# A decoder layer on 8 cores: cache copies in 4 KB elements from ScalarE's queue, three key tiles, a merge summed by TensorE, and paired last slices

## What was changed

The copies are cut into elements of two rows (4 KB), even and odd pairs apart, and issued from ScalarE's program behind its own work, at other places of the lists: 12 more during attention, fewer between slices 0 and 5 (every 7th step in place of every 4th), the rest in the last slice. The prompt merge multiplies all three groups on VectorE into bfloat16 over the float32 rows; TensorE turns and adds them with matmuls against the identity; ScalarE empties the bank and GpSimd spreads the columns. Cached keys get a third tile, and the steps of the samples are spread over 8 gate blocks a batch in place of 7. In the MLP, slices 6 and 7 sum in one bank before VectorE adds them. At the start, GpSimd holds back the loads behind block 0's input and first weights. The layout of some tiles is shifted to fit.

```diff
-        KTc.append(ar.alloc(BF16, 2, 1664))
+        KTc += [ar.alloc(BF16, 2, 1664) for _ in range(2)]
...
-                bt, j = (k - 2) // 7, (k - 2) % 7
+                bt, j = (k - 2) // 8, (k - 2) % 8
...
-                if bt < 4 and j in (0, 1, 3, 5):
+                if bt < 4 and j in (0, 2, 4, 6):
...
-                FM += [("d", 6, tt), ("d", 7, tt)]
+                FM.append(("d", 7, tt))
...
+        def by_pairs(a):
+            return a.rearrange("(a j r) c -> j a r c", j=2, r=2)
...
-                    COPIES.append((kvs_o[g][n, r0:r0 + nr, :], caches[g][n, 8 + r0:8 + r0 + nr, :]))
+                    COPIES.append((by_pairs(kvs_o[g][n, r0:r0 + nr, :]), by_pairs(caches[g][n, 8 + r0:8 + r0 + nr, :])))
+        CP = {}
+        for U in range(2, 21):
+            CP["O", U, 1] = 4 if U < 6 else 1 if U < 9 else 2
+        for x in SEQ[SEQ.index(("yw",)):]:
+            if x[0] == "cB" and x[2] < 4:
+                CP[x] = 1
+        for x in (("g", 7, 0), ("g", 7, 2), ("g", 7, 4)):
+            CP[x] = 1
+        for k in range(4, NT, 2):
+            CP["wo", k] = 1
...
+        for x, j in FMIX:
+            if j % 7 == 0:
+                CP[x] = 1
+        for tt in range(13):
+            CP["d", 7, tt] = 1
+        cp_left = list(COPIES)
+
+        def act_copies(x):
+            for _ in range(CP.get(x, 0)):
+                if cp_left:
+                    o, i = cp_left.pop(0)
+                    act.dma_start(out=o, in_=i).then_inc(S["d_cpy"], 16)
...
                 for s in range(4):
-                    m = pe.transpose(pbf[...], yat[:, 4 * c + s, 128 * hc:128 * hc + 128], identb)
-            m.then_inc(S["mm"], 1)
+                    for g in range(3):
+                        m = pe.matmul(ps[B.bank(key)][:, 128 * s:128 * s + 128], merged(g)[:, 4 * c + s, 128 * hc:128 * hc + 128], identb, start=(g == 0), stop=(g == 2))
+                m.then_inc(S["mm"], 1)
...
+                    parts = (6, 7) if G == 7 else (G,)
...
+                        for P, fi in itertools.product(parts, range(4)):
+                            m = pe.matmul(ps[B.bank(key)][:, :], hid[P % 2][bi][:, fi, ...], wdn_t[P % 2][:, fi, ...],
+                                          start=(P == parts[0] and fi == 0), stop=(P == G and fi == 3))
...
-            dve.tensor_tensor(u2, u2, w2, ALU.mult).then_inc(S["ys"], 1)
-            dve.tensor_tensor(u2, u2, u0, ALU.add).then_inc(S["ys"], 1)
-            dve.tensor_tensor(yat[...], u2, u1, ALU.add).then_inc(S["yat"], 1)
+            for g in range(3):
+                u, w = weighted(g, c)
+                dve.tensor_tensor(merged(g)[...], u, w, ALU.mult).then_inc(S["ys"], 1)
...
+            pool.wait_ge(S["d_xm0"], 16)
             pool.dma_start(out=xqT, in_=xqt.rearrange("p (k n) -> p k n", k=KC)).then_inc(S["d_xq"], 16)
...
-            for bi in range(1, NB):
-                pool_xm(bi)
-            pool_w(2)
-            pool_xp(0)
-            pool_xp(1)
+            pool_xm(1)
...
+                    pool.tensor_copy(yaT[...], ytmp[c % 2]).then_inc(S["yat"], 1)
...
-                if x[0] == "ss" and x[1] + 2 < NSEQ:
+                if x[0] == "ss" and x[1] + 3 < NSEQ:
                     pool.wait_ge(S["mm"], B.end(x))
-                    pool_kt(x[1] + 2)
+                    pool_kt(x[1] + 3)
...
-            for x, j in FMIX:
-                if j % 4 == 0:
-                    copy_at(B.end(x if x[0] == "u" else x + (1,)))
-            while left:
-                copy_at(B.end(("u", 7, 0, 0)))
```

More of the change, by code:

```diff
@@ L171, in build_program @@
                      "vo1 qb0 qbd sx smx spa spd ep yae "
-                     "d_smk d_kt0 d_kt1 d_vc0 d_vc1 d_vc2 d_vc3 d_wcv0 d_wcv1 d_stc d_cst "
+                     "d_smk d_kt0 d_kt1 d_kt2 d_vc0 d_vc1 d_vc2 d_vc3 d_wcv0 d_wcv1 d_stc d_cst "
                      "hs us uu c0 cv bs yc cst "
@@ L248, in build_program @@
         wts2 = ar.alloc(F32, 2, 16, 4)
-        yat = ar.alloc(BF16, 16, 256)
-        KTc.append(ar.alloc(BF16, 2, 1664))
-        ar.free(Ug[0], Ug[1], wts, wtd, wts2, yat)
+        ytmp = [ar.alloc(BF16, 2, 4, 128) for _ in range(2)]
+        KTc += [ar.alloc(BF16, 2, 1664) for _ in range(2)]
+        ar.free(Ug[0], Ug[1], wts, wtd, wts2, *ytmp)
         Vc = [ar.alloc(BF16, 13, 258) for _ in range(4)]
@@ L270, in build_program @@
         hid = [[mixB[bi][:, 4 * par:4 * par + 4, :] for bi in range(NB)] for par in range(2)]
+        Wo = ar.alloc(BF16, KC, D)
         lnt = ar.alloc(F32, 2, D)
@@ L273, in build_program @@
         wup_t, wdn_t = [ar.alloc(BF16, KC, 512)], [ar.alloc(BF16, 4, D)]
-        Wo = ar.alloc(BF16, KC, D)
         xf = [ar.alloc(F32, D) for _ in range(3)]
@@ L428, in build_program @@
             elif x[0] == "ya":
-                B.add(x, pbank(), "yae2", x[1] + 1)
+                for hc in range(2):
+                    k = 2 * x[1] + hc
+                    B.add(x + (hc,), k % 4, "yae2", k + 1)
         TAB = list(TABN)
@@ L445, in build_program @@
                     GS.append(("pv", bt - 1))
-                if bt < 4 and j in (0, 1, 3, 5):
-                    GS.append(("ss", 4 * bt + (0, 1, 3, 5).index(j)))
-                if bt < 4 and j == 6:
+                if bt < 4 and j in (0, 2, 4, 6):
+                    GS.append(("ss", 4 * bt + j // 2))
+                if bt < 4 and j == 7:
                     GS.append(("tp", bt))
@@ L716, in pe_merge @@
             c = x[1]
-            pe.wait_ge(S["yat"], c + 1)
-            bank_free(x)
-            pbf = ps[B.bank(x)].bitcast(BF16)
+            pe.wait_ge(S["ys"], 3 * c + 3)
             for hc in range(2):
+                key = x + (hc,)
+                bank_free(key)
                 for s in range(4):
-                    m = pe.transpose(pbf[:, 512 * hc + 128 * s:512 * hc + 128 * s + 128], yat[:, 4 * c + s, 128 * hc:128 * hc + 128], identb)
-            m.then_inc(S["mm"], 1)
+                    for g in range(3):
+                        m = pe.matmul(ps[B.bank(key)][:, 128 * s:128 * s + 128], merged(g)[:, 4 * c + s, 128 * hc:128 * hc + 128], identb, start=(g == 0), stop=(g == 2))
+                m.then_inc(S["mm"], 1)
         def pe_sample_scores(n):
@@ L737, in pe_sample_scores @@
             rw = slice(32 * nl, 32 * nl + 32)
-            kt = KTc[n % 2]
-            pe.wait_ge(S["d_kt%d" % (n % 2)], 16 * (n // 2 + 1))
+            kt = KTc[n % 3]
+            pe.wait_ge(S["d_kt%d" % (n % 3)], 16 * (n // 3 + 1))
             for hf in range(2):
@@ L824, in pe_gates @@
                             pe.wait_ge(S["d_wao"], 16)
-                            pe.wait_ge(S["yae2"], 4)
+                            pe.wait_ge(S["yat"], 4)
                         bank_free(key)
@@ L870, in pe_out @@
                         pe.wait_ge(S["d_wdn%d" % (G % 2)], 16 * (G // 2 + 1))
-                    for name, done in HID[G, bi].items():
-                        pe.wait_ge(S[name], done)
+                    if G == 7 and tt == 0:
+                        pe.wait_ge(S["d_wdn0"], 64)
+                    parts = (6, 7) if G == 7 else (G,)
+                    for P in parts:
+                        for name, done in HID[P, bi].items():
+                            pe.wait_ge(S[name], done)
                     for hf in range(2):
@@ L875, in pe_out @@
                         bank_free(key)
-                        for fi in range(4):
-                            m = pe.matmul(ps[B.bank(key)][:, :], hid[G % 2][bi][:, fi, tt % 4 * 128:tt % 4 * 128 + 128], wdn_t[G % 2][:, fi, hf * 512:(hf + 1) * 512], start=(fi == 0), stop=(fi == 3))
+                        for P, fi in itertools.product(parts, range(4)):
+                            m = pe.matmul(ps[B.bank(key)][:, :], hid[P % 2][bi][:, fi, tt % 4 * 128:tt % 4 * 128 + 128], wdn_t[P % 2][:, fi, hf * 512:(hf + 1) * 512],
+                                          start=(P == parts[0] and fi == 0), stop=(P == G and fi == 3))
                         m.then_inc(S["mm"], 1)
@@ L907, in act_program @@
                     c = x[1]
[L908 to L913, removed]
+                    if c > 1:
+                        act.wait_ge(S["yat"], c - 1)
+                    for hc in range(2):
+                        act.wait_ge(S["mm"], B.end(x + (hc,)))
+                        act.copy(ytmp[c % 2][:, hc], ps[B.bank(x + (hc,))].rearrange("p (s q) -> p s q", s=4)).then_inc(S["yae2"], 1)
+                act_copies(x)
             act_gates()
             act_out()
+            assert not cp_left
         def row_tile(U, t):
@@ L1278, in dve_weights, with merged @@
                 dve.tensor_tensor(wtd[:, g], wts[:, g], wts2[:, 0], ALU.mult).then_inc(S["yw"], 1)
+        def merged(g):
+            return Ug[g].bitcast(BF16)
         def weighted(g, c):
@@ L1285, in dve_merge @@
         def dve_merge(c):
-            u0, u1, (u2, w2) = weighted(0, c)[0], weighted(1, c)[0], weighted(2, c)
             dve.wait_ge(S["yw"], 15)
```

(40 more changed lines are left out.)

## What the kernel has to compute

```python
z = x @ w_in                                  # conv B | conv C | conv h | q,k,v of 3 groups | 2 gates
yc, conv_state = short_conv(gb, gc, hc, conv_prev, conv_w)
for gi, (window, dil) in enumerate(((128, 1), (512, 4), (2048, 16))):
    q, k = rope(zq, pos), rope(zk, pos)
    if kv_prev is None:                       # prompt: banded, dilated attention
        o, lse = dilated_attn_prompt(q, k, v, dil)
    else:                                     # sample: 8 new rows against a cache
        o, lse, kv = dilated_attn_sample(q, k, v, kv_prev[gi], dil, window)
        # kv: the cache moved up by 8 rows, with the new keys and values behind it
wts = softmax(stack(lses), axis=0)
ya = sum(wts[g] * outs[g] for g in range(3))
mixed = sig(g1) * (yc @ w_conv_out) + sig(g2) * (ya @ w_attn_out)
x1 = layer_norm(ALPHA * x + mixed @ w_o)
x2 = layer_norm(ALPHA * x1 + square(relu(x1 @ w_up)) @ w_down)
```

## The kernel as it stood

| What | Value |
|---|---|
| time, median of 3 runs | 1518.59 us (1518.43 to 1527.45) |
| profiled execution: its time, span of its slowest core | 1507.79 us, 1506.7 us |
| TensorE, VectorE, ScalarE, GpSimd busy | 80%, 49%, 34%, 16% of the span |
| SyncE's hardware queue; GpSimd's queue, as shares of 16 DMA engines | 35.2% (133.53 MB); 33.6% (70.55 MB) |
| one cache copy of 1008 KB (`kv2048s`), median from issue to landing | 42.6 us |
| one slice of `w_up`, median from issue to landing | 65.5 us |

### Profiler output for the unedited kernel

How to read it: one execution, slowest core, us unless ns; L and a number is a source line. 1 busy time by engine, 2 the same in 40 slices (tenths; PEclk the granted TensorE clock), 3 DMA queues, 4 the chain that set the end, 5 groups by cost and what they waited for, 6 DMA issues and landing times.

```text
span 1506.7 us, 22209 instructions; the slowest of 8 cores (1476.6 to 1506.7 us)
## 1 busy us (share of the span) xinstructions
PE 1200.2 (80%) x7246; PEld 622.7 (41%) x7364; DVE 741.4 (49%) x1150; ACT 515.8 (34%) x924; POOL 245.9 (16%) x203
## 2 busy tenths in 40 slices
PE   3787889669985678786859779899999998607994
PEld 2454554345542234343425334444444443203442
DVE  2564658425546443232323488555365362502888
ACT  1253445354542353131322156622412313002442
POOL 4332334300004010110100043200000000000244
PEclk9898999868998789898979989999999998958997
DMA  9968335932854186969655864599999999992112
GB/s 170 180 138 178 108 121 161 191 130 91 164 120 134 56 117 114 150 92 141 88 99 97 224 182 154 100 153 166 169 170 153 162 166 171 160 183 62 57 70 112
DMA packets 62061, 205.50 MB, mean 136 GB/s; under 512 B 6144, under 2 KB 41088, under 8 KB 57216
## 3 DMA queue, kind: packets, MB, share of 16 engines
q1 hardware_dynamic: 20656, 133.53, 35.2%
q0 software_dynamic: 41296, 70.55, 33.6%
HBM read 255.01 MB, written 106.89 MB: 240 GB/s over the span
## 4 chain that ended last, share of the span: by engine, by line
PE 62%; DMA 14%; DVE 8%; ACT 5%; issue 5%; another core or an unknown queue 4%; POOL 1%; DVEq 0%; ACTq 0%; SPq 0%; POOLq 0%
PE ps L577 15%; PE ps L877 15%; PE ps L863 15%; DMA arena<-kc 6%; PE ps L843 3%; DMA arena<-xmt 3%; PE ps L632 3%; PE ps L670 2%; PE ps L774 2%; DMA arena<-rows 2%; PE ps L742 1%; DMA vnew<-arena 1%; PE ps L818 1%; DMA arena<-wqk 1%
## 5 line engine op out<-in xcount | busy, mean ns | idle before, releaser
L577 PE MATMUL ps<-arena 128*128 128x512 bf16 (+2 forms) x1702 | 358.5, 360 | 64.3 <-DMA arena<-xmt 26.7
L863 PE MATMUL ps<-arena 128*128 128x512 bf16 (+1 forms) x1254 | 243.3, 350 | 60.2 <-DMA arena<-wup 57.6
L577 PEld LDWEIGHTS ps<-arena 128*128 128x128 bf16 x1760 | 159.9, 103 | 232.3 <-issue 104.1
L877 PE MATMUL ps<-arena 128*128 128x512 bf16 x1065 | 242.2, 385 | 12.2 <-DMA arena<-wdn 6.7
L1114 ACT ACTIVATE arena<-ps 128x512 f32<-128x512 f32 (+1 forms) x160 | 82.1, 529 | 319.3 <-PE ps L863 318.8
L863 PEld LDWEIGHTS ps<-arena 128*128 128x128 bf16 x1280 | 115.6, 99 | 183.0 <-issue 65.7
L1425 DVE TENSOR_TENSOR arena<-ps,arena 128x512 f32<-128x512 f32 x238 | 163.0, 690 | 45.4 <-DVE arena L1425 24.5
L877 PEld LDWEIGHTS ps<-arena 128*128 128x128 bf16 x1088 | 107.3, 99 | 141.5 <-issue 18.9
L1413 DVE TENSOR_TENSOR arena<-arena 128x512 bf16<-128x512 f32 (+1 forms) x80 | 52.3, 653 | 213.3 <-ACT arena L1114 213.3
L1060 ACT ACTIVATE arena<-ps,arena 128x512 f32<-128x512 f32 (+1 forms) x80 | 49.7, 623 | 190.0 <-PE ps L577 187.9
L1187 DVE TENSOR_REDUCE arena<-ps 128x4 f32<-128x1024 f32 x48 | 58.5, 1218 | 60.6 <-PE ps L670 60.6
(11 more groups left out here) (133 smaller groups left out, 1288.8 us busy)
## 6 DMA issues: line engine op xcount, KB each, us to landing
kv512s<-c SPq DMA_DIRECT2D x16, 1008.0 KB, 6.4
kv2048s<-c SPq DMA_DIRECT2D x16, 1008.0 KB, 42.6
arena<-kc POOLq DMA_DIRECT2D x16, 832.0 KB, 16.1
arena<-vc POOLq DMA_DIRECT2D x16, 832.0 KB, 17.3
arena<-tabs SPq DMA_DIRECT2D x21, 512.0 KB, 5.2
arena<-xm SPq DMA_DIRECT2D x17, 512.0 KB, 4.6
y<-arena SPq DMA_DIRECT2D x17, 512.0 KB, 2.6
arena<-wup POOLq DMA_DIRECT2D x8, 1024.0 KB, 65.5
```

Of the source, the lines that this page charges most:

```text
L577: m = pe.matmul(ps[B.bank(key)][:, 0:n], w[:, kc, :], xsrc[:, kc, tok], start=(kc == 0), stop=(kc == KC - 1))
L863: m = pe.matmul(ps[B.bank(x)][:, 0:n], wup_t[G % 2][:, kc, fi * 128:(fi + 1) * 128], x1B[bi][:, kc, :], start=(kc == 0), stop=(kc == KC - 1))
L877: m = pe.matmul(ps[B.bank(key)][:, :], hid[G % 2][bi][:, fi, tt % 4 * 128:tt % 4 * 128 + 128], wdn_t[G % 2][:, fi, hf * 512:(hf + 1) * 512 ...
```

## Expected

The prediction took TensorE to bound most of the span, with gains where it stands still and behind its last matmul: 60 + 16 + 16 + 8 + 8 - 8 = 100 us off 1518, about 1418; it predicted 1416, between 1383 and 1455.

## Timing with the edit

The kernel now needs 51.4% more time.

The changed kernel takes 2320.57 us (median of 4 runs, 2297.35 to 2345.08) against 1521.84 us for the kernel before: 1.5135 times as long (95% interval 1.5048 to 1.5221). The profiled execution took 2297.75 us. Ratios and single times in this document come from executions in which neither half of the chip ran longer at a lower clock than the other; a median that holds other executions too differs for that reason.

The account below looks back on a forecast made before the run.

Parts of the forecast that it names:

- The step that failed: Stretch before the w_up wait: some 20 MB of copies at about 160 GB/s leave, smaller elements hold up weights less; 60 us.
- The rival that the prediction named: Attention: full queue holds ScalarE, and TensorE, 3 us at each of 27 large copies; about 1551 us, slower chance 0.03.
- Weights and tail: MLP slices: w_up wait and slow matmuls behind it nearly go, 60 us; at the end, halved VectorE additions save 16.
- Cached keys: TensorE's 33.8 us of waits for cached keys: a third tile and wider spacing take half, 16 us.
- Start: TensorE's 26.7 us input wait: held-back loads land the first block sooner, the next blocks later; 8 us gained.
- Merge: Four merge waits, 24.1 us: without the alternation of GpSimd and VectorE about 8 us go.
- Copies in attention: Attention: 12 more copies there and 96 issues in ScalarE's program lose 8 us.
- Other weights: Loads of the convolution's and output projection's weights: the prediction's sum has no term for waits on them.

## Afterwards

### Why the prediction was wrong

The forecast was about 1416 us, between 1383 and 1455, and faster with a chance of 0.93. The kernel takes 2320.57 us.

**The main cause.** The copies were put into a form whose outermost dimension is 2, and such a copy runs on 2 of the 16 DMA engines. One MB then needs 19.70 us (53 GB/s, some 27 GB/s for each of two); with an outermost dimension of 4 it needs 9.76 us (again some 27 GB/s for each of four). In a stretch of 550 us in which only such copies ran, 0.13 of the 16 engines was busy, and the queue counted two packets more than elements for each copy, with 4 four more. The Trainium skill, DMA: Bandwidth & Descriptors, section "Why a DMA increments its semaphore by 16 and not by 1", gives the rule: the number of engines is the largest up to 16 that divides the slowest dimension of both sides. The traces agree with it, by that share, by these packets and by the halved time with 4.

Eighty large copies at 19.7 us are 1576 us of draining, more than the whole kernel before took. The queue holds few of them (the first two were issued in 0.6 us each, the fifth in 20.6), so the engine that issues stands still: the median issue of a `kv2048s` copy went from 0.5 to 16.2 us, and 42% of the chain is ScalarE at these instructions. With nothing changed but that dimension, 16 in place of 2, the kernel took 1464.07 us; between the two profiled executions, 2297.75 and 1457.91 us, 840 us are this one number. Counted on TensorE, 92 of the 840 us are slower matmuls (1304.4 us busy against 1211.9, both 7428 matmuls) and the rest is standing still: stopped again and again, it was granted 0.773 of its clock on the slowest core against 0.913.

**The step that failed** is the one that let the copies keep their pace in their new form: it expected only that "in smaller elements the copies should also hold up the weights less". It read the change of form as one of element size. It did not ask how the new order of dimensions spreads a copy over the engines, and it counted the copies' 20 MB at about 160 GB/s, the rate of the old kernel, where they drain at 53 GB/s. Size was beside the point: elements of 8 KB with the same outermost 2 gave 2270.59 us, and 4 KB elements on 14 to 16 engines the same time as plain runs (0.9679 and 0.9657 of before).

**The rival that the prediction named** was the right mechanism, ScalarE held up at its issues while its queue is full, and was priced at 1551 us with a chance of 0.03 for any slowdown over 1%. Its sizes failed: 3 us for each of 27 copies, where 16 us for each of 80 were due. The forecast's sum gave the issues in ScalarE's program, with 12 more copies in attention, 8 us; they take 42% of the chain, some 970 us by its span. That the copies moved to ScalarE is not the cause, though: with each copy again one plain run, still from ScalarE, the kernel took 1461.1 us, and the kernel before, with the new form alone and from SyncE, took 2434.72 us.

**The other terms** are seen in the kernel with plain copies, which took 1461.1 us where the sum gave 1418; so even without the main error the time lies above the range. They were not undone one by one, so each is read from the landmarks below and from waits. The landmarks are three kinds of TensorE's matmuls (line, count, min/median/max ns, first to last start): weighted sums of attention, cached keys, down projection. The first three lines are of the kernel before, the others of that with plain copies:

```profile
L699 PE MATMUL ps<-arena x384: 189/193/247, 79.0 to 437.5; 128*128 128x65 bf16 x192
L742 PE MATMUL ps<-arena x128: 218/379/632, 559.2 to 779.4; 128*32 128x512 bf16 x96, 128*32 128x128 bf16 x32
L877 PE MATMUL ps<-arena x1065: 377/379/635, 971.5 to 1489.6; 128*128 128x512 bf16 x178
```

```profile
L728 PE MATMUL ps<-arena x384: 190/193/262, 79.0 to 468.4; 128*128 128x65 bf16 x192
L772 PE MATMUL ps<-arena x128: 219/379/634, 603.1 to 804.9; 128*32 128x512 bf16 x96, 128*32 128x128 bf16 x32
L911 PE MATMUL ps<-arena x1065: 376/379/631, 993.7 to 1438.7; 128*128 128x512 bf16 x178
```

- Weights and tail. The wait for w_up was to go, 60 us, and paired last slices were to shorten VectorE's tail, 16 us. The down projection runs 445.0 us in place of 518.1, 73 us less. The waits for w_up (57.6 us) and w_down (6.7 us) are gone, some 64 of it; the halved additions account for at most the other 9. The 60 us were right, and they came by the copies' places, not by the new form: copies left this stretch, whose DMA share fell from 1.00 to 0.63 (980 to 1300 us). The tail behind the last matmul did not shrink: 17.1 us before, 17.4 with plain copies. The forecast had TensorE done well before the end, while its last down matmul starts at 1489.6 of 1506.7 us.
- Cached keys. A third tile and wider spacing were to give 16 us. The stretch of their matmuls is 18.4 us shorter, and the wait for them fell from 33.8 to 2.1 us.
- Start. Later loads held back were to bring block 0 sooner, 8 us. It gave nothing: TensorE waits 26.6 us for its input, before 26.7.
- Merge. The sum on TensorE in place of turns of GpSimd and VectorE was to give 8 us. Its wait is 23.0 us, before 24.1: VectorE still does three operations a step ahead of TensorE.
- Copies in attention. Twelve more of them and the issues from ScalarE were to cost 8 us. It is 31 us by the last weighted sum, 44 by the first cached keys. The DMA share from 200 to 420 us rose from 0.56 to 0.79, the key stores (`k2048p`) land in 27.6 us in place of 13.8 in the middle, and GpSimd waits for them 26.6 us in place of 6.2. That these extra copies, and not the queue they come from, make this loss was not tried apart.
- Other weights, which the forecast put at nothing. Two waits are new, 14.1 us for the convolution's weights (w_cv, between the weighted sums and the cached keys) and 17.7 us for those of the output projection (w_o). These loads land in 34.3 and 36.2 us in place of 17.5 and 20.5. The copies moved into earlier stages are a likely cause, but that was not tried alone.

```profile
PE ps L873 <- DMA arena<-wo: 17.7, 1, 17.7
...
PE ps L606 <- DMA arena<-wcv: 14.1, 1, 14.1
```

### What to carry to other kernels

When a diff reorders the dimensions of a DMA, look at the outermost one before the element size: here it set how many of the 16 engines worked, and 1 MB on two of them took 19.70 us, on four 9.76. The full queue stopped the program that issued, so the slow copies cost ScalarE's work when they stood in its program, and in SyncE's the stores behind them. To read it from a profile: here a low DMA share (about 0.2) with long issue times (16 us) meant few engines; in the kernel before a share of 1.00 with issues of 0.5 us meant that the engines were the limit. Counting a queue's packets against the copies' elements gave the number of engines.

### What the runs showed that was not expected

- A full queue shows as issue time: 19.70 us for 1 MB with two engines, 9.76 with four. With 14 to 16 it did not fill in this kernel, and an issue of a large copy took 0.6 to 0.8 us in the middle.
- Elements of 4 KB on 14 to 16 engines and runs of a whole copy gave the same time of the kernel. Slices of w_up did land sooner in the middle beside 4 KB elements (16.9 us against 23.8), but TensorE waited for them in neither kernel.
- In the 550 us in which nothing but copies ran, TensorE's granted clock stood at 0.50, the lower of its two levels, 1.2 GHz.
